# The products with the scale table to GpSimd, and half of x's squares to VectorE, at the inner borders

## The edit

GpSimd gets the products of x with the scale table, in halves, for both tiles of each inner border. VectorE, in their place, squares and sums the second half of x; ScalarE squares the first half only. GpSimd clears the gate table's buffer after its products, and two of the seven fillers between the layers go.

```diff
@@ -141,7 +141,7 @@
 
 
 FIRST_FILL = (4, 5, 8)
-FFN_FILL, TURN_FILL = 7, 1
+FFN_FILL, TURN_FILL = 5, 1
 
 
 
@@ -152,7 +152,14 @@
 
 def squares(n, half=1):
 
-    return n + 1 if n < TT else TT + 2 * (n - TT) + half + 1
+    if n < TT:
+        return n + 1
+    return TT + sum(1 if norm[2] == "x" else 2 for norm in NORMS[TT:n]) + (1 if NORMS[n][2] == "x" else half + 1)
+
+
+def x_norms(n):
+
+    return sum(norm[2] == "x" for norm in NORMS[TT:n + 1])
 
 
 def last_norm(n):
@@ -291,6 +298,8 @@
         s_act_hi = sem("act_hi_split")
         s_sq = sem("squares_summed")
         s_silu = sem("silu_done")
+        s_sq_x = sem("second_half_of_x_squared_by_vector")
+        s_scaled = sem("x_times_scale_by_pool")
 
         s_lo = sem("lo_split")
         s_roped = sem("roped")
@@ -529,6 +538,14 @@
                 nc.gpsimd.tensor_copy(shift_t[:, :], acc[:, :]).then_inc(s_shift, 1)
                 pool.wait_ge(s_shift, done)
 
+            def scaled(l, mid, t):
+
+                pool.wait_ge(s_table, 4 * l + (2 if mid else 4))
+                for half in range(2):
+                    cols = slice(512 * half, 512 * half + 512)
+                    pool.wait_ge(s_xup, xup_no(l, mid, t, half))
+                    nc.gpsimd.tensor_tensor(hbuf[:, t, cols], x[:, t, cols], scale_t[:, cols], ALU.mult).then_inc(s_scaled, 1)
+
             nc.gpsimd.memset(ang[:, 0], 0.0)
             nc.gpsimd.memset(posf[:, :], 0.0).then_inc(s_woken, 1)
             pool.wait_ge(s_woken, 1)
@@ -581,8 +598,9 @@
                 finish(n + 1, 1, l, 2)
                 pool.wait_ge(s_table, 4 * l + 2)
                 finish_shift(n + 2, 2 * l + 1)
+                for t in range(TT):
+                    scaled(l, True, t)
                 more = l + 1 < DEPTH
-                pool.wait_ge(s_xup, xup_no(l, True, 1))
                 seed(gate_t, l, GT2, s_bias[0])
                 if more:
                     pool.wait_ge(s_h, 8 * l + 4)
@@ -594,6 +612,8 @@
                     finish(n + 4, 1, l + 1, 0)
                     pool.wait_ge(s_table, 4 * l + 4)
                     finish_shift(n + 5, 2 * l + 2)
+                    for t in range(TT):
+                        scaled(l, False, t)
 
 
         @block.scalar
@@ -731,7 +751,7 @@
                     nc.scalar.activation(ps[:, 0:2, :].rearrange("p b n -> p (b n)"), x[:, t, :], ACT.Square,
                                          scale=(2.0 * D) ** -0.5, accum_out=ssq[:, t, 0:1]).then_inc(s_sq, 1)
                     return
-                for half in range(2):
+                for half in range(2 if of == "y" else 1):
                     cols = slice(512 * half, 512 * half + 512)
                     if of == "y":
                         act.wait_ge(s_y, y_no(l, mid, t, half))
@@ -740,6 +760,8 @@
                     nc.scalar.activation(junk[:, cols], ps[:, 2 * t + half, :] if of == "y" else x[:, t, cols], ACT.Square,
                                          scale=float(D) ** -0.5, accum_out=ssq[:, t, half:half + 1]).then_inc(s_sq, 1)
                 act.wait_ge(s_sq, squares(n))
+                if of == "x":
+                    act.wait_ge(s_sq_x, x_norms(n))
                 act.wait_ge(s_base, n - TT + 1)
                 nc.scalar.activation(root[:, t:t + 1], ssq[:, t, 1:2], ACT.Sqrt, bias=base[:, t:t + 1]).then_inc(s_root, 1)
 
@@ -1141,22 +1163,21 @@
                 at = (slice(None), j % 2, slice(None), slice(t * P, (t + 1) * P))
                 act_lo(l, "m", 2 * j + t, m_lo[at], ps[:, PTB + t, 0:256].rearrange("p (k n) -> p k n", k=2), m_hi[at])
 
-            def scaled(l, mid, t):
-
+            def squared(l, mid, t):
+
+                n = NORMS.index((l, mid, "x", t))
                 dve.wait_ge(s_xup, xup_no(l, mid, t))
-                for half in range(2):
-                    cols = slice(512 * half, 512 * half + 512)
-                    nc.vector.tensor_tensor(hbuf[:, t, cols], x[:, t, cols], scale_t[:, cols], ALU.mult).then_inc(s_dve, 1)
-                    links[0] += 1
-                    if half == 0:
-                        first_half(NORMS.index((l, mid, "x", t)))
-                made[t] = links[0]
+                if n - 2 >= TT:
+                    dve.wait_ge(s_sq, squares(n - 1))
+                nc.vector.tensor_tensor_reduce(junk[:, 512:1024], x[:, t, 512:1024], x[:, t, 512:1024], 1.0 / D, 0.0,
+                                               ALU.mult, ALU.add, ssq[:, t, 1:2]).then_inc(s_sq_x, 1)
+                first_half(n)
 
             def normed(l, mid, t):
 
                 inverse_root(NORMS.index((l, mid, "x", t)))
                 wait_rstd(dve, NORMS.index((l, mid, "x", t)))
-                dve.wait_ge(s_dve, made[t])
+                dve.wait_ge(s_scaled, 2 * x_norms(NORMS.index((l, mid, "x", t))))
                 for i in range(2):
                     cols = slice(512 * i, 512 * i + 512)
                     shift = shift_t[:, cols]
@@ -1176,6 +1197,8 @@
 
                 t = NORMS[n][3]
                 dve.wait_ge(s_sq, squares(n))
+                if NORMS[n][2] == "x":
+                    dve.wait_ge(s_sq_x, x_norms(n))
                 dve.wait_ge(s_base, n - TT + 1)
                 nc.vector.tensor_scalar(rms[:, t, 0:1], ssq[:, t, 1:2], base[:, t:t + 1], -ROOT_K, ALU.add,
                                         ALU.mult).then_inc(s_dve, 1)
@@ -1257,14 +1280,13 @@
                 gated(l, mid, 0)
                 added(l, mid, 0)
                 if more:
-                    dve.wait_ge(s_table, 4 * l + (2 if mid else 4))
-                    scaled(l, mid, 0)
+                    squared(l, mid, 0)
                     dve.wait_ge(s_shift, 2 * l + (1 if mid else 2))
                     normed(l, mid, 0)
                 gated(l, mid, 1)
                 added(l, mid, 1)
                 if more:
-                    scaled(l, mid, 1)
+                    squared(l, mid, 1)
                     normed(l, mid, 1)
                     h_lo(to, kind)
```

## What the kernel has to compute

```python
def _rmsnorm(x, g):
    xf = x.astype(jnp.float32)
    y = xf * lax.rsqrt(jnp.mean(xf * xf, axis=-1, keepdims=True) + NORM_EPS)
    return (y * g.astype(jnp.float32)).astype(x.dtype)
...
    h = _rmsnorm(x, g_pre_mix) * (1.0 + sc1) + sh1
    proj = h @ w_in
...
    x = x + gt1 * _rmsnorm(mixed @ w_out, g_post_mix)

    h = _rmsnorm(x, g_pre_ffn) * (1.0 + sc2) + sh2
    f = (jax.nn.silu(h @ w_gate) * (h @ w_up)) @ w_down
    return x + gt2 * _rmsnorm(f, g_post_ffn)
```

## Baseline

| what | us |
|---|---|
| median of three runs | 853.24 (853.02 to 853.32) |
| the profiled execution, its own time | 853.19 |
| span of its profile | 851.3 |
| TensorE busy | 838.8 (99%) |
| VectorE busy | 656.8 (77%) |
| ScalarE busy | 435.2 (51%) |
| GpSimd busy | 123.8 (15%) |
| the 7 fillers between the layers, in all | 1.75 |

### Profiler output for the unedited kernel

How to read it: one execution, slowest core, us unless ns; L and a number is a source line. 1 busy time by engine, 2 the same in 40 slices (tenths; PEclk the granted TensorE clock), 3 DMA queues, 4 the chain that set the end, 5 groups by cost and what they waited for, 6 DMA issues and landing times.

```text
span 851.3 us, 11545 instructions
## 1 busy us (share of the span) xinstructions
PE 838.8 (99%) x4146; PEld 695.3 (82%) x4146; DVE 656.8 (77%) x1181; ACT 435.2 (51%) x683; POOL 123.8 (15%) x92
## 2 busy tenths in 40 slices
PE   8999999999999999999999999999999999999997
PEld 5877888888878888888888788888887788888885
DVE  5789899888787776786689799898887766645743
ACT  4665555555657434443466545455565745334422
POOL 4800300302210022030420040040040000000300
PEclk9999999999999999999999999999999999999999
DMA  8998566667417788787437766657642475665611
GB/s 340 380 336 286 199 231 231 250 224 271 149 51 285 280 289 311 267 304 279 177 143 277 257 233 229 226 197 271 239 149 99 181 289 199 240 247 180 221 51 50
DMA packets 35226, 194.08 MB, mean 228 GB/s; under 512 B 4705, under 2 KB 4961, under 8 KB 18146
## 3 DMA queue, kind: packets, MB, share of 16 engines
q1 hardware_dynamic: 33842, 189.64, 60.8%
q0 software_dynamic: 1328, 3.71, 1.3%
HBM read 192.29 MB, written 1.05 MB: 227 GB/s over the span
## 4 chain that ended last, share of the span: by engine, by line
PE 93%; DMA 3%; DVE 1%; ACT 1%; issue 1%; SPq 1%; DVEq 0%
PE ps L1414 27%; PE ps L1416 26%; PE ps L1415 26%; PE ps L1492 4%; DMA wide_t<-scale_first 3%; PE ps L1549 2%; PE ps L1436 1%; PE ps L1437 1%; PE ps L1571 1%; PE ps L1570 1%; PE ps L1548 1%; PE ps L1569 1%; PE ps L1531 1%; PE ps L1439 1%; PE ps L1501 1%
## 5 line engine op out<-in xcount | busy, mean ns | idle before, releaser
L925 DVE TENSOR_TENSOR w_lo<-raw,w_hi 128x2048 fp32r<-128x2048 f32 (+2 forms) x130 | 297.9, 2299 | 59.4 <-ACT w_hi L614 57.9
L1414 PE MATMUL ps<-w_hi,t_hi 128*128 128x512 f32 (+2 forms) x816 | 320.8, 393 | 2.9 <-DVE t_lo L1005 2.7
L1416 PE MATMUL ps<-w_hi,t_lo 128*128 128x512 f32 (+2 forms) x816 | 313.8, 385 | 0.0
L1415 PE MATMUL ps<-w_lo,t_hi 128*128 128x512 f32 (+2 forms) x816 | 313.1, 384 | 0.0
L614 ACT ACTIVATE w_hi<-raw 128x2048 fp32r<-128x2048 f32 (+2 forms) x132 | 248.4, 1884 | 30.6 <-DMA raw<-w_stream 22.2
L1414 PEld LDWEIGHTS ps<-w_hi,t_hi 128*128 128x128 f32 x816 | 153.4, 188 | 35.7 <-DVE w_lo L925 2.9
L1416 PEld LDWEIGHTS ps<-w_hi,t_lo 128*128 128x128 f32 x816 | 153.2, 188 | 30.9
L1415 PEld LDWEIGHTS ps<-w_lo,t_hi 128*128 128x128 f32 x816 | 153.5, 188 | 28.5
L518 POOL PARTITION_ALL_REDUCE wide_t<-wide_t x20 | 79.8, 3989 | 571.9 <-DVE wide_t L953 571.0
L953 DVE SCALAR_TENSOR_TENSOR wide_t<-ada,cs,wide_t 128x1024 f32<-128x1024 f32 x80 | 110.3, 1378 | 0.3
L886 ACT ACTIVATE relu<-ps 128x256 f32<-128x256 f32 x44 | 16.9, 385 | 147.4 <-PE ps L1416 147.4
(11 more groups left out here) (194 smaller groups left out, 835.5 us busy)
## 6 DMA issues: line engine op xcount, KB each, us to landing
raw<-w_stream SPq DMA_DIRECT2D x128, 1024.0 KB, 5.9
ada<-w_ada SPq DMA_DIRECT2D x80, 512.0 KB, 5.2
wide_t<-gains POOLq DMA_DIRECT2D x7, 512.0 KB, 5.0
raw<-w_stream SPq DMA_DIRECT2D x4, 656.0 KB, 6.7
mixed<-scale_first SPq DMA_DIRECT2D x2, 1024.0 KB, 10.6
wide_t<-shift_first SPq DMA_DIRECT2D x4, 512.0 KB, 10.5
wide_t<-scale_first SPq DMA_DIRECT2D x2, 1024.0 KB, 11.4
ada<-shift_first SPq DMA_DIRECT2D x4, 512.0 KB, 11.8
```

What stands on the lines that cost most here:

```text
L925: nc.vector.tensor_tensor(w_lo[:, U % RING, a:n], raw[:, U % RAW, a:n], w_hi[:, U % RING, a:n].bitcast(F32), ALU.subtract).then_inc(s_lo, 1)
L1414: nc.tensor.matmul(dst, hi, w_h, start=first, stop=False)
L1415: nc.tensor.matmul(dst, hi, w_l, start=False, stop=False)
L1416: return nc.tensor.matmul(dst, lo, w_h, start=False, stop=last)
```

## Timing with the edit

Run time went up by 0.67%.

The changed kernel takes 859.4 us (six runs, 857.92 to 859.89) against 853.49 us for the kernel before in the same rounds: 5.9 us more, ratio 1.0067, 95% interval 1.0058 to 1.0077. The profiled execution's span is 857.3 us against 851.3. TensorE is still the last to end, but no longer always at work: between 427 and 447 us it stands idle for 4.18 us in one piece.

What follows compares the result with a forecast made beforehand. TensorE, busy 99% of the span, was taken to bound the kernel, with VectorE's serial work holding it up at inner borders. A 1.1 us gain against a 2.0 us exclusion loss gave 855.2 us, range 852.7 to 857.5.

Steps and rivals of the forecast that it cites:

- the start of GpSimd's products: At the inner borders: GpSimd's first product waits only until VectorE's second update of x is over, about 249.1 us.
- GpSimd and VectorE exclude one another for a whole instruction: At the inner borders: a 128x32 VectorE sum took 1.03 us instead of 0.18 beside a 1.09 us GpSimd copy.
- The size of that loss: Four exposed tiles, two at the layer border, one at each other: h 0.6 us later; 2.4 us, less slack 2.0.
- The price of a GpSimd product: At the inner borders: 1.1 us each, as its two inputs of 512 are as many elements as the copy read.
- the move of work alone would gain 1.1 us: About 0.25 us at each mid-layer border, 0.6 between layers; rival if products hold up no VectorE instruction: 852.1 us.
- the two fillers only filled a wait: Between the layers: the two fillers taken away only filled a wait of TensorE; no size given.
- The upper end, 857.5 us: At the inner borders: if GpSimd wins both times against VectorE, the loss doubles, to about 857.5 us.

## Looking back

### Why the prediction was wrong

The kernel was forecast at 855.2 us, at most 857.5, with a chance of 0.49 that it would be slower by over 0.2%; 859.4 us came. It is slower, as the forecast time said, but the main cause is one that the prediction did not have, the late start of GpSimd between the layers, with 3.0 of the 5.9 us lost. There 11.1 us lie between GpSimd's reconfiguration and its first product, while x is ready after about 7. With this start brought forward alone (the shift table summed one step earlier) the kernel took 856.2 us instead of 859.4, and with nothing but a one-column GpSimd product put into the kernel before, and VectorE waiting for it, it took 3.1 us more than that kernel.

- **The step that failed** is the start of GpSimd's products. The prediction let the first one wait only until x is updated ("the first must wait until VectorE's second update of x is over") and carried this from the first border to all four tiles that it counted. At the first tile between the layers GpSimd is not free by then: it has just summed a table across partitions and copied it, and before it multiplies it is reconfigured. This costs 3.0 us, more than the whole loss forecast. In the two mid-layer borders the same start is over before x is ready. A trace of the kernel before had a sign of it: its first GpSimd arithmetic, at 8.24 us, stood behind 7.34 us of "issue", with the record of a reconfiguration at their start.
- That GpSimd and VectorE exclude one another for a whole instruction: the rows fit it. VectorE's square of half of x took 1.67 us beside GpSimd's product and 0.69 us without it, its first correction of the inverse root 0.45 instead of 0.22 us. These 0.98 + 0.23 us are the 1.21 us by which h came later: it began 4.71 us after VectorE began to update x, and would have begun after 3.50 us where GpSimd had not yet started. With GpSimd's products cut to a quarter the square took 0.84 us and the first correction 0.22, and the kernel went from 2.9 us above the kernel before, with the late start taken away, to 0.9 us below it. The Trainium skill, on "SBUF — State Buffer", section "Who interferes with whom", says that a VectorE instruction with two SBUF inputs contends with a GpSimd instruction that reads SBUF; the trace agrees.
- The size of that loss, 0.6 us at each of four tiles and 2.0 us in all: too small, 2.9 us with the late start taken away. The price of a GpSimd product, 1.1 us, was close (1.25 us undisturbed). The term was mis-sized because it was worked out at the second tile of the first border, and the kernel before differs from tile to tile: from the update of x to h it took 4.43 us there and 3.74 us at both tiles between the layers. With the change and the late start taken away it takes 4.71 us at all of them, so the loss is 0.28 us at the one and 0.97 us at each of the others. That 2.0 us came near 2.9 is in part luck: it set 0.6 us where 0.28 and where 0.97 were measured.
- That the move of work alone would gain 1.1 us, 0.25 at each mid-layer border and 0.6 between the layers: right in sign, and shown in part. With GpSimd's products cut to a quarter the kernel ran 0.9 us faster than before (0.2 to 1.8). TensorE's wait of 0.24 us before the second tile of the mid-layer borders was gone, but between the layers h came only 0.10 us sooner at each tile. Where GpSimd had not yet started, VectorE could have begun h 3.50 us after it began the update of x (its last correction begins at 435.17 us, and h follows 0.19 us later where nothing is in the way) instead of 3.74, so 0.24 us sooner.
- That the two fillers only filled a wait: right. With 24 of them instead of 5 the kernel took 859.25 us, and with the products cut to a quarter TensorE still waited 0.20 us for h after the five.
- The upper end, 857.5 us, was said to be the loss doubled; twice 2.0 us on the kernel before is 857.2.

So the 5.9 us are about 3.0 us late start and 2.9 us exclusion, the latter net of what the move of work gains.

### What to carry to other kernels

Before handing GpSimd a new kind of work, look at what it does just before: between its partition sums and its first elementwise product this kernel shows 7 to 12 us in which nothing but two records of a few ns appears, and only a border with more slack than that hides them. Price the move by what the relieved engine does in the same moments, too: between the layers the two GpSimd products held VectorE up by 1.2 us per tile, where the work moved away was worth 0.24 us on the path. And work out such a loss at every place where it falls: the same new chain of 4.71 us was 0.28 us longer than the old one at one tile and 0.97 us at another. An idle engine is free help only if it shuts out nobody.

### What the runs showed of the hardware

- From the copy that ends a partition sum's table to the first elementwise product, with GpSimd's reconfiguration between them, it took 6.84 and 7.13 us where the DMA engines were busy for 32% and 38% of the wait, and 11.09 us where it was 77% (11.14 and 11.88 us in two other runs at that border). That the weights' transfers slow it is only suggested by these waits; no run held the transfers back to test it. The same engine went from a partition sum to a copy with no such gap: 0.06 us in the changed kernel, from 424.46 to 424.52 us.
- A GpSimd product of 128x512 took 1.25 us undisturbed and 1.63 to 1.74 us beside VectorE; a VectorE product of the same shape took 0.69 us.
- TensorE's granted clock fell to its lower level, 1.2 GHz, after the 4.18 us in which it stood idle: 0.50 from 441.3 to 443.3 us, 0.57 on average over the first four microseconds. It cost nothing here, because VectorE's chain was the later one: TensorE's next products followed the second tile's h by 1.89 us, and by 1.88 us where 24 fillers kept the clock at 1.00.
